# Recurrent chunks: the last inverse level on its 64 by 64 corner, and a quarter-size update of the turned copy at the fifth level

**Profile.** How to read it: one execution, slowest core, us unless ns; L and a number is a source line. 1 busy time by engine, 2 the same in 40 slices (tenths; PEclk the granted TensorE clock), 3 DMA queues, 4 the chain that set the end, 5 groups by cost and what they waited for, 6 DMA issues and landing times.

```text
span 2007.6 us, 21980 instructions
## 1 busy us (share of the span) xinstructions
PE 1916.0 (95%) x8205; PEld 939.3 (47%) x8205; DVE 602.8 (30%) x1001; ACT 472.7 (24%) x811; POOL 204.1 (10%) x236
## 2 busy tenths in 40 slices
PE   6999999899999999999998999989999999999997
PEld 3554788745563333333333443643563333333333
DVE  2154576632242123223133002211242223213213
ACT  3145333232331111111112004331331111111113
POOL 2000444211010000000000000231010000000000
PEclk9999998899999999999999999999999999999999
DMA  6210100016049999999995112203049999999991
GB/s 179 84 43 0 43 1 1 1 63 254 0 168 379 423 424 422 423 424 423 423 424 202 42 43 88 80 0 145 25 173 416 425 422 423 425 422 422 425 423 74
DMA packets 88365, 465.76 MB, mean 232 GB/s; under 512 B 22255, under 2 KB 24415, under 8 KB 47354
## 3 DMA queue, kind: packets, MB, share of 16 engines
q1 hardware_dynamic: 77024, 448.88, 55.1%
q10 hardware_dynamic: 6682, 8.25, 1.2%
q0 software_dynamic: 4608, 7.92, 1.1%
HBM read 467.59 MB, written 6.29 MB: 236 GB/s over the span
## 4 chain that ended last, share of the span: by engine, by line
PE 81%; DMA 11%; DVE 3%; ACT 2%; issue 1%; POOL 0%; SPq 0%; ACTq 0%; DVEq 0%; POOLq 0%
PE ps L995 76%; DMA W<-in_moe_w 11%; PE ps L1583 1%; PE ps L1179 1%; PE ps L1554 1%; DVE XI L1848 1%; DMA xin<-in_x 0%; DVE HT L1673 0%; PE ps L1116 0%; DVE XJ L1844 0%; PE ps L1391 0%; POOL memN L562 0%; PE ps L1004 0%; DVE KKt L1805 0%; ACT HT L909 0%
## 5 line engine op out<-in xcount | busy, mean ns | idle before, releaser
L995 PE MATMUL ps<-W,xgT 128*64 128x512 f32 x2048 | 454.2, 594 | 6.3 <-DMA W<-in_moe_w 5.0
L995 PE MATMUL ps<-HT,W 128*128 128x512 f32 (+1 forms) x896 | 403.2, 609 | 18.8 <-DVE HT L1673 10.4
L995 PEld LDWEIGHTS ps<-HT,W 128*128 128x128 f32 (+1 forms) x896 | 171.8, 194 | 237.5 <-issue 224.1
L995 PEld LDWEIGHTS ps<-W,xgT 128*64 128x64 f32 x2048 | 143.5, 137 | 287.6 <-issue 272.0
L2072 DVE TENSOR_TENSOR XT<-ps,XT 128x512 f32<-128x512 f32 x240 | 166.0, 692 | 239.8 <-PE ps L995 239.8
L995 PE MATMUL ps<-W,act 128*64 128x512 f32 x1024 | 232.3, 595 | 2.8 <-ACT ysb L958 2.8
L995 PE MATMUL ps<-spread,ysb 128*128 128x512 f32 x512 | 228.3, 599 | 3.2 <-ACT ysb L958 3.2
L2064 DVE TENSOR_TENSOR act<-ps,sl 128x256 f32<-128x256 f32 x64 | 26.9, 420 | 446.2 <-ACT sl L953 446.2
L995 PEld LDWEIGHTS ps<-spread,ysb 128*128 128x128 f32 x512 | 94.6, 190 | 136.5 <-issue 136.5
L995 PEld LDWEIGHTS ps<-W,act 128*64 128x64 f32 x1024 | 70.8, 137 | 136.4 <-issue 136.4
L949 ACT ACTIVATE hs<-ps 128x512 f32<-128x512 f32 x64 | 38.2, 597 | 387.3 <-PE ps L995 387.3
(11 more groups left out here) (381 smaller groups left out, 1748.8 us busy)
## 6 DMA issues: line engine op xcount, KB each, us to landing
W<-in_moe_w SPq DMA_DIRECT2D x256, 1024.0 KB, 18.0
W<-in_moe_w SPq DMA_DIRECT2D x64, 2048.0 KB, 19.2
W<-in_od_w_in SPq DMA_DIRECT2D x6, 2048.0 KB, 8.0
W<-in_ev_w_in SPq DMA_DIRECT2D x3, 2048.0 KB, 7.9
W<-in_xa_wq SPq DMA_DIRECT2D x2, 2048.0 KB, 8.9
W<-in_xa_wo SPq DMA_DIRECT2D x2, 2048.0 KB, 10.8
hrows<-hk ACTq DMA_DIRECT2D x8, 512.0 KB, 11.9
W<-in_od_w_out SPq DMA_DIRECT2D x2, 2048.0 KB, 7.8
```

The lines of the kernel that those rows point to most:

```text
L995: return te.matmul(o, l, r, start=first, stop=last)
```

**Starting point.**

- median of 3 runs: 2003.88 us (2002.32 to 2012.78)
- profiled execution, its own time: 2009.39 us
- its span: 2007.6 us
- TensorE (PE) busy: 1916.0 us, 95%
- VectorE (DVE) busy: 602.8 us, 30%
- ScalarE (ACT) busy: 472.7 us, 24%
- GpSimd (POOL) busy: 204.1 us, 10%
- chain that ended last: PE 81%, DMA 11%, DVE 3%, ACT 2%

**Reference program.**

```python
def rwkv7_scan(r, decay, k, v, a_vec, b_vec):
    # S_t = S_{t-1} diag(decay_t) + (S_{t-1} a_t) b_t^T + v_t k_t^T ;  y_t = S_t r_t
    def step(state, inp):
        r_t, w_t, k_t, v_t, a_t, b_t = inp
        sa = jnp.einsum('bhvk,bhk->bhv', state, a_t)
        state = state * w_t[:, :, None, :] + sa[..., None] * b_t[:, :, None, :] + v_t[..., None] * k_t[:, :, None, :]
        y = jnp.einsum('bhvk,bhk->bhv', state, r_t)
        return state, y
    _, ys = lax.scan(step, jnp.zeros((B, H, N, N), jnp.float32), xs)
```

**Change tried.** At level 6 only one 64x64 corner of each head's system links the two halves of the chunk. The first product now reads that corner straight from `MA`, with 64 rows and 64 columns, and writes PSUM partitions 64 to 127; copy, second product and addition act on 64 partitions. The level-6 masks on VectorE and GpSimd go, and their semaphores count one less in each chunk. At level 5 the product that updates `XI`, and its addition, shrink to rows 0 to 63 and columns 0 to 31 of each head. The other level-5 product is as before.

```diff
--- before.py
+++ after.py
@@ -31,6 +31,7 @@
 NCH = SEQ // CH
 LEVELS = 7
 SQUARE = 5
+CORNER = 6
 EPS = 1e-6
 GN_EPS = 64e-5
 DECAY = 0.6065306597126334
@@ -550,7 +551,6 @@
                     if following:
                         g.tensor_tensor(AR[:, :, 0, :], KKt[:, :, t], Epp[:, :, :], ALU.mult)
                         g.tensor_tensor(BT[:, :, :], At[:, :, t], Em[:, :, :], ALU.mult)
-                    mask_level(c, 6)
                     if following:
                         g.tensor_tensor(KT[:, :, :], Kt[:, :, t], Em[:, :, :], ALU.mult).then_inc(s["ck_el"], 1)
 
@@ -808,7 +808,11 @@
                     for l in range(1, LEVELS):
                         for r in range(2):
                             act.wait_ge(s["iv_u"], c * (2 * LEVELS - 2) + (2 * l + r - 1))
-                            sc.activation(UL[r][:, :, :].rearrange("p j t -> p (j t)"), ps[:, r, :], ACT.Copy).then_inc(s["iv_ul"], 1)
+                            if l == CORNER:
+                                sc.activation(UL[r][64:128, :, 0:64], ps[64:128, r, 0:256].rearrange("p (j t) -> p j t", j=4),
+                                              ACT.Copy).then_inc(s["iv_ul"], 1)
+                            else:
+                                sc.activation(UL[r][:, :, :].rearrange("p j t -> p (j t)"), ps[:, r, :], ACT.Copy).then_inc(s["iv_ul"], 1)
                         if l == 2:
                             act.wait_ge(s["akv_done"], c + 1)
                             sc.activation(AKV[:, :], ps[:, 3, :], ACT.Copy).then_inc(s["akv_in"], 1)
@@ -1225,11 +1229,15 @@
                         for r in range(2):
                             k = 2 * (l - 1) + r
                             pe.wait_ge(s["iv_x"], c * (2 * LEVELS) + (k + 1))
-                            pe.wait_ge(s[("iv_tl", "iv_tr")[r]], c * (LEVELS - 1) + l)
+                            if l < CORNER:
+                                pe.wait_ge(s[("iv_tl", "iv_tr")[r]], c * (CORNER - 1) + l)
                             if c and l == 1 and r == 1:
                                 pe.wait_ge(s["ck_sd"], c)
                             for j in range(4):
-                                ins = mm(ps[:, r, j * P:j * P + P], TL[r][:, j, :], XI[r][:, j, :])
+                                if l == CORNER:
+                                    ins = mm(ps[64:128, r, j * HD:j * HD + HD], MA[c % 2][0:64, j, r, 0, 64:128], XI[r][0:64, j, 0:64])
+                                else:
+                                    ins = mm(ps[:, r, j * P:j * P + P], TL[r][:, j, :], XI[r][:, j, :])
                             ins.then_inc(s["iv_u"], 1)
                         if l == 1:
                             pe.wait_ge(s["ck_kraw"], 4 * c + 4)
@@ -1254,8 +1262,11 @@
                             pe.wait_ge(s["iv_ul"], c * (2 * LEVELS - 2) + (k + 1))
                             for j in range(4):
                                 if l == SQUARE:
-                                    mm(ps[:, 5 + r, j * HD:j * HD + HD], XJ[r][:, j, :], halves(UL[r][:, j, :], l)[0])
-                                ins = mm(ps[:, (2, 4)[r], j * HD:j * HD + HD], UL[r][:, j, :], halves(XJ[r][:, j, :], l)[1])
+                                    mm(ps[0:64, 5 + r, j * 32:j * 32 + 32], XJ[r][0:64, j, 0:64], UL[r][0:64, j, 0:32])
+                                if l == CORNER:
+                                    ins = mm(ps[0:64, (2, 4)[r], j * HD:j * HD + HD], UL[r][64:128, j, 0:64], XJ[r][64:128, j, 64:128])
+                                else:
+                                    ins = mm(ps[:, (2, 4)[r], j * HD:j * HD + HD], UL[r][:, j, :], halves(XJ[r][:, j, :], l)[1])
                             ins.then_inc(s["iv_v"], 1)
 
                     if c + 1 < NCH:
@@ -1830,7 +1841,7 @@
                             weighted_keys(3)
                         if 2 <= l <= 5 and c + 1 == NCH:
                             bonus(l - 2)
-                        if l + 1 < LEVELS:
+                        if l + 1 < CORNER:
                             dve.wait_ge(s["iv_u"], c * (2 * LEVELS - 2) + (k + 1))
                             masked(TL[0], c, 0, l + 1).then_inc(s["iv_tl"], 1)
                         for r in range(2):
@@ -1838,10 +1849,14 @@
                             dve.wait_ge(s["iv_x"], c * (2 * LEVELS) + (k + r + 1))
                             w = 1 << l
                             if l == SQUARE:
-                                o = halves(flat(XI[r]), l)[0]
-                                st.then(ve.tensor_tensor(o, ps[:, 5 + r, 0:256].rearrange("p (b w) -> p b w", w=w), o, ALU.add))
-                            o = halves(flat(XJ[r]), l)[1]
-                            ins = ve.tensor_tensor(o, ps[:, (2, 4)[r], 0:256].rearrange("p (b w) -> p b w", w=w), o, ALU.add)
+                                o = XI[r][0:64, :, 0:32]
+                                st.then(ve.tensor_tensor(o, ps[0:64, 5 + r, 0:P].rearrange("p (b w) -> p b w", w=w), o, ALU.add))
+                            if l == CORNER:
+                                o = XJ[r][0:64, :, 64:128]
+                                ins = ve.tensor_tensor(o, ps[0:64, (2, 4)[r], 0:256].rearrange("p (b w) -> p b w", w=w), o, ALU.add)
+                            else:
+                                o = halves(flat(XJ[r]), l)[1]
+                                ins = ve.tensor_tensor(o, ps[:, (2, 4)[r], 0:256].rearrange("p (b w) -> p b w", w=w), o, ALU.add)
                             if l < SQUARE:
 
                                 st.then(ins)
```

**Estimate beforehand.** TensorE's weight loads were taken to set the pace late in each chunk. Saving 3.2 us less about 1.0 us of idle time gives 2.2 us, four chunks 8.8 us: 2003.9 - 8.8 = 1995.1 us, range 1990.5 to 2001.

**Outcome.** New time over old: 1.0068, so slower.

The changed kernel takes 2022.45 us (median of 20 runs, 2013.18 to 2025.15), the kernel before 2007.07 us in as many runs beside it (2000.15 to 2012.80): the ratio is 1.0068, with a 95% interval of 1.0053 to 1.0084. The forecast was 1995.1 us, with a range of 1990.5 to 2001, so the time moved the other way and lies outside the range.

What follows compares the result with a forecast made beforehand.

Steps and rivals of the forecast that it cites:

- only an uncertainty: TensorE's granted clock: 0.50 for 10 us after a chunk opening with little TensorE work; no term in the forecast time.
- halving the width of sixteen passes at level 5 saves 1.1 us: Level 5's second stage, each chunk: sixteen of 32 passes go from 128 to 64 columns, 1.93 to 0.85 us.
- level 6 on its corner: Level 6, each chunk: all 32 passes halved, twice 1.1 us saved, before the idle time laid open.
- waits of TensorE for the additions and the `UL` copy: Between the levels, each chunk: about 1.0 us of other engines' work shows as idle time; the copy itself some 0.2 us shorter.
- the masks of level 6: At level 6: the masks go, but nothing waits for them, so no gain was counted.
- The way to the slower side: Levels 5 and 6: added idle time gives two more low-clock stretches, about 5 us each; about 2006 us; slower by over 0.5%: 0.06.

**Why the prediction was wrong.**

The forecast was a gain of 8.8 us; the mean rose by 13.4 us, from 2007.6 to 2021.0 us. Of the 22.2 us between them about 9 are a wrong price of the small products at level 5, and 13 are the clock, for which the sum had no term.

**The main cause: with the small products TensorE's clock falls.** The prediction took the clock as it was and called it only an uncertainty, tied to idle time. In the changed kernel the granted clock falls to 0.50, that is from 2.4 to 1.2 GHz, in or right behind levels 5 and 6 of all four chunks. In two chunks this happens inside level 5's stage, with no idle time of TensorE in it; in the 10 us up to the first of these falls TensorE was busy 9.38 us, exactly as in the same 10 us of the kernel before, where the clock stayed at 1.00. With level 5's small products alone in the kernel before, the clock fell inside that stage in all four chunks, TensorE busy up to each fall, and the mean rose by 10.4 us. The next chunk's scores, which the change doesn't touch, take 3.71 us at half clock in place of 1.93 us. Over all executions of the change the mean clock is 0.9705 against 0.9798, and the estimate of lost time (mean time x (1 - mean clock)) rises from 40.5 to 59.6 us, by 19 us, which is more than the whole loss.

That it is the products and not the moment or the busy time was shown by fillers, products whose result nobody reads: with four 128x128 products of 512 columns put among the small ones of each chunk, the low stretches at those places were gone and the mean clock was 0.9791. With 64x64 fillers of 64 columns at the same places it was 0.9702. In the 20 us around chunk 0's end TensorE was busy 19.69 us with either, at a clock of 1.00 and 0.74. The page "TensorE: Matmul & The Clock Gate" of the Trainium skill (section "What's actually happening") says that the clock is set by how busy TensorE has recently been, and that it has two levels, 1.2 and 2.4 GHz. The trace agrees on the two levels; but the same recorded busy time, 19.69 of 20 us, went with 1.00 and with 0.74, so the recorded busy time alone doesn't tell the clock here, and the measurement decides.

**Wrong: that halving the width of sixteen passes at level 5 saves 1.1 us.** The prediction priced a pass by the columns of its weights, 1.93 us for sixteen loads of 128 columns and 0.85 us for sixteen of 64. Both prices came from long runs of products of one shape, and the second was misread: 0.85 us is the busy time of those loads alone, with 0.33 us idle beside it. From the start of those products to that of the next group 1.02 us pass in the kernel before:

```profile
292.27 1.09 PE L995 MATMUL ps<-XJ,TOK 128*64 128x128 f32 x16
293.29 2.00 PE L1179 MATMUL ps<-AKV,XJ 128*128 128x64 f32 x16
```

So the two prices allow 0.9 us and not 1.1. The larger error is that at level 5 a 64x64 product and a 128x128 product alternate: the stage went from 3.58 to 4.75 us at full clock, 1.2 us lost in each chunk, a miss of 2.3 us, about 9 us in four chunks. From a full product to the small one behind it 0.36 us pass, which is most of the full product's own 0.43 us; a full product behind another follows after 0.22 us. With the same products issued four small ones and then four full ones, the stage took 3.23 us and the kernel 2011.68 us, 1.0019 of before in place of 1.0068. The page "TensorEngine Tiling (Array Packing)" of the Trainium skill (section "Key Properties") says that changing the tiling mode drains TensorE; the 0.36 us of this trace agree with it. Even grouped, the stage is 0.29 us shorter than before and not 1.1 us: its sixteen small passes take 1.2 us, and its sixteen full ones 2.1 us, where they took 1.8 us with nothing but full ones around them.

**Right in its net, by luck in its terms: level 6 on its corner.** The prediction took 2.2 us off level 6's 32 passes and gave 1.0 us back as waits of TensorE for the additions and the `UL` copy, 1.2 us net. With level 6's part of the change alone and the clock at 1.00 it took 2.79 us in place of 4.02 us: 1.23 us. But the waits were 0.37 and 0.18 us, 0.55 us in all and not 1.0, and so the passes gave about 1.8 us (1.23 + 0.55) and not 2.2; the two misses of about 0.4 us cancelled. The 1.8 us are what twice 0.9 us gives, the price as read rightly above. And that kernel took 2009.13 us against 2007.0 us beside it, a ratio of 0.9998 (0.9974 to 1.0021), because the clock took back as much: lost clock 47.0 us against 40.5 us.

**Right, and without weight: the masks of level 6.** They went from VectorE and GpSimd, and nothing had waited for them.

**The sum.** At full clock the change brings 4 x (1.17 - 1.23), next to nothing, if level 6 gains in it what it gained alone; that leaves all 13.4 us by which the mean rose to the clock. By the estimate of lost clock it is 19 us of clock against a gain of 5.7 us, which is more gain than the two stages have. The clock's share is thus 13 to 19 us; the estimate is the upper end, as a low clock costs nothing where TensorE waits for others. The way to the slower side was named (about 2006 us), but with added idle time as its cause, and the falls inside level 5 come without any. It counted two more low stretches; in the profiled execution there are four new ones, one in each chunk, while one at an opening (312 to 323 us) went.

What stays open: what it is in the small products that the clock follows, as the large filler has more rows, more columns and more moving columns, and takes longer; whether at level 6 the small products do it alone or together with the 0.55 us of idle time that they open; how levels 5 and 6 share the clock's loss, since each alone lowers the mean clock to about 0.977 and both together to 0.9705; and where a typical execution of the change loses the 9 us more than the profiled one.

**What to carry to other kernels.**

Before cutting a TensorE-bound stage down to smaller products, look at the granted clock there: here a stage that was busy all the time, but with products on a corner of the array, fell to half clock and took the unchanged work behind it along (3.71 us in place of 1.93 us). Price small products in the order in which they will be issued, and from start to start, not from the busy time of their loads: a small and a full one in turn took 0.14 us more than two full ones here, and four of one shape in a row before four of the other took 1.5 us off a 4.75 us stage. A part of a change that gains at full clock (1.23 us of 4.02) is to be measured over many executions, as the clock differs from one to the next.

**What the runs showed that was not expected.**

- TensorE recorded busy for 19.69 of 20 us had a mean clock of 0.74 with 64x64 products in the mix and 1.00 with 128x128x512 ones among them.
- Added work cost nothing where it kept the clock up: with sixteen fillers of about 1.0 us each the mean was 2021.6 us against 2021.0 us, and lost clock 42.2 us against 59.6 us.
- A 128x128 product of 512 columns in f32, alone among 64x64 ones, takes about 1.0 us from its start to the next product's; 0.44 us had been put down for it.
- One kernel's executions spread over 12 us (2013.18 to 2025.15), and their clocks over 0.968 to 0.975, the slower the lower.
